# Expert output rows: one eviction and one later store per expert, and the row-placing steps spread over an expert

## The diff under test

`rows_out` becomes one activation over both banks into a buffer `y_row` of 1024 columns, which lies over `yc` and `ysq`. The store, now one transfer of the whole row, moves to a function `rows_store` that is called after `split_hi` of tile 8. `places` is cut into five functions that are called between the blocks of the last even expert (the seventh of eight). The last two steps of it no longer wait for one another, and each raises `rows_placed`.

```diff
+        with nc.sbuf_tensor("y_row", [P, D], F32) as y_row:
+            pass
         yc = sb("yc", [2, SEQ])
         ysq = sb("ysq", [2, SEQ])
...
-            pool.wait_ge(rows_placed, 1)
+            pool.wait_ge(rows_placed, 2)
...
             def rows_out(n):
 
-                for half in range(2):
-                    nc.scalar.activation(y_parts[half], ps[:, 4 + half, :], ACT.Copy).then_inc(m_yhi, 1)
-                    act.wait_ge(m_yhi, n * 2 + (half + 1))
-                    act.dma_start(y_rows[bass.ds(n * P, P), 512 * half:512 * half + 512], y_parts[half]).then_inc(y_landed, 16)
+                nc.scalar.activation(y_row[:, :].rearrange("p (m n) -> p m n", m=2), ps[:, 4:6, :], ACT.Copy).then_inc(m_yhi, 2)
+
+            def rows_store(n):
+
+                act.wait_ge(m_yhi, n * 2 + 2)
+                act.dma_start(y_rows[bass.ds(n * P, P), :], y_row[:, :]).then_inc(y_landed, 16)
...
                 rows_out(n)
                 split_hi(act, T_MOE + 7, g)
                 gate_of(T_MOE + 5, g)
-                for c in range(8, 12):
+                split_hi(act, T_MOE + 8, g)
+                rows_store(n)
+                for c in range(9, 12):
                     split_hi(act, T_MOE + c, g)
...
-                act.wait_ge(y_landed, n * 32 + 32)
+                act.wait_ge(y_landed, n * 16 + 16)
...
+            def last_even_expert(n, g0):
+                first_block(n, g0)
+                plain_block(g0 + 1)
+                rows_of_slots()
+                plain_block(g0 + 2)
+                two_rows()
+                plain_block(g0 + 3)
+                for c in range(2):
+                    gate_of_row(c)
+                    plain_block(g0 + (4 + c))
+                kept_rows()
+                plain_block(g0 + 6)
+                place_rows()
...
-            places()
             with dve.Fori(0, again * (N_EXP // 2) + (N_EXP // 2 - 1)) as pair:
...
-            even_expert(again * N_EXP + (N_EXP - 2), again * (N_EXP * N_MB) + (N_EXP - 2) * N_MB)
+            last_even_expert(again * N_EXP + (N_EXP - 2), again * (N_EXP * N_MB) + (N_EXP - 2) * N_MB)
```

More of the change, by code:

```diff
@@ L200, in build @@
         earlier, bound = lam_mul[:, 1, 1, 0:TT], lam_mul[:, 1, 1, TT:TT + 1]
-        y_parts = [a[:, :, :].rearrange("p j n -> p (j n)") for a in (yc, ysq)]
         kept = [[xn[:, t, :] for t in range(TT)],
@@ L1326, in last_out_lo, with rows_of_slots @@
                                             ALU.subtract).then_inc(m_ylo, 1)
-            def places():
+            def rows_of_slots():
                 link(nc.vector.tensor_scalar(place, slot_of[:, :, 0:N_EXP], P - 0.5, float(N_EXP * P - P), ALU.is_ge, ALU.mult))
@@ L1336, in places, with two_rows @@
                                                     op1=ALU.mult))
+            def two_rows():
                 link(nc.vector.tensor_reduce(pair_row[:, 0, :], place, AX.X, ALU.max))
@@ L1339, in places, with gate_of_row, kept_rows @@
                 link(nc.vector.tensor_tensor(pair_row[:, 1, :], pair_row[:, 1, :], pair_row[:, 0, :], ALU.subtract))
[L1340 to L1343, removed]
+            def gate_of_row(c):
+                link(nc.vector.tensor_tensor(own_gate, place, spread(pair_row[:, c, :], N_EXP), ALU.is_equal))
+                link(nc.vector.tensor_tensor(own_gate, own_gate, eg2, ALU.mult))
+                link(nc.vector.tensor_reduce(pair_gate[:, c, :], own_gate, AX.X, ALU.add))
+            def kept_rows():
                 link(nc.vector.tensor_scalar(bound, count_max, P + 0.5, float(N_EXP * P), ALU.is_gt, ALU.mult))
@@ L1349, in places, with place_rows @@
                 link(nc.vector.tensor_tensor(pair_row[:, 0, :], pair_row[:, 0, :], earlier, ALU.mult))
-                nc.vector.tensor_copy(row_of[:, 1, :], pair_row[:, 1, :])
-                link(nc.vector.tensor_scalar(row_of[:, 0, :], pair_row[:, 0, :], float(P), None, ALU.max))
-                dve.sem_inc(rows_placed, 1)
+            def place_rows():
+                nc.vector.tensor_copy(row_of[:, 1, :], pair_row[:, 1, :]).then_inc(rows_placed, 1)
+                nc.vector.tensor_scalar(row_of[:, 0, :], pair_row[:, 0, :], float(P), None, ALU.max).then_inc(rows_placed, 1)
             def add_kept(c, t):
```

## What the kernel has to compute

```python
def swiglu(h, w_gu, w_down):
    g, u = jnp.split(h @ w_gu, 2, axis=-1)
    return (jax.nn.silu(g) * u) @ w_down

def moe_swiglu(h, router_w, w_gu, w_down):
    ...
    logits = (xf @ router_w).astype(jnp.float32)
    top_val, top_idx = lax.top_k(logits, TOP_K)      # TOP_K = 2 of N_EXPERTS = 8
    gates = jax.nn.softmax(top_val, axis=-1)
    ...
    ys = lax.map(expert_block, (xs, block_e)).reshape(m_rows, d)   # swiglu, D_FF_EXPERT = 3584
    out = jnp.zeros((t, d), jnp.float32).at[row_tok].add(ys.astype(jnp.float32) * row_w[:, None])
```

## The kernel as it stood

| | before |
|---|---|
| time, median of 3 runs | 1494.98 us |
| profiled execution: time / span | 1493.63 us / 1491.8 us |
| TensorE busy | 1451.6 us (97%) |
| VectorE busy | 1187.2 us (80%) |
| ScalarE busy | 1008.9 us (68%) |
| mean granted TensorE clock | 0.989 |
| DMA, mean over the span | 299 GB/s |

### Profiler output for the unedited kernel

The page is one execution under the profiler, slowest core; times in us unless marked ns, Lnnn a source line. Parts: engine busy times, 40 slices in busy tenths (PEclk is TensorE's granted clock), DMA queues, the critical chain, the costliest instruction groups (busy, mean ns, idle before and its releaser), DMA issues. The chain is left out here.

```text
span 1491.8 us, 19220 instructions
## 1 busy us (share of the span) xinstructions
PE 1451.6 (97%) x6703; PEld 1197.0 (80%) x6703; DVE 1187.2 (80%) x974; ACT 1008.9 (68%) x910; POOL 23.7 (2%) x30
## 2 busy tenths in 40 slices
PE   8989999999989899999999999999999999999997
PEld 6868888877877688888888888888888888888875
DVE  6886545557877788888888888888888888888995
ACT  6656344456656677777777777777777777777765
POOL 3000000000000000000000000000000000000100
PEclk9989999999989999999999999999999999999999
DMA  9814555544514699999999999999999999999980
GB/s 352 330 57 168 199 195 174 193 169 152 190 57 170 232 371 376 368 371 371 355 371 375 377 378 369 384 338 379 376 376 373 379 350 369 375 367 381 425 322 29
DMA packets 65806, 445.39 MB, mean 299 GB/s; under 512 B 7586, under 2 KB 7784, under 8 KB 13928
## 3 DMA queue, kind: packets, MB, share of 16 engines
q1 hardware_dynamic: 60328, 431.13, 75.8%
q0 software_dynamic: 2992, 9.50, 1.6%
q10 hardware_dynamic: 2448, 4.26, 0.8%
HBM read 434.90 MB, written 9.96 MB: 298 GB/s over the span
## 5 line engine op out<-in xcount | busy, mean ns | idle before, releaser
L322 DVE TENSOR_TENSOR w_lo<-raw,w_hi 128x2048 fp32r<-128x2048 f32 x409 | 929.1, 2280 | 203.8 <-ACT w_hi L316 203.1
L316 ACT ACTIVATE w_hi<-raw 128x2048 fp32r<-128x2048 f32 x409 | 779.4, 1910 | 287.9 <-PE ps L333 282.8
L331 PE MATMUL ps<-w_hi,x_hi 128*128 128x512 f32 (+1 forms) x1184 | 470.0, 397 | 16.0 <-DVE w_lo L322 6.3
L333 PE MATMUL ps<-w_hi,x_lo 128*128 128x512 f32 (+1 forms) x1184 | 461.0, 389 | 0.0
L332 PE MATMUL ps<-w_lo,x_hi 128*128 128x512 f32 (+1 forms) x1184 | 460.5, 389 | 0.0
L331 PEld LDWEIGHTS ps<-w_hi,x_hi 128*128 128x128 f32 x1184 | 224.4, 189 | 65.1 <-DVE w_lo L322 10.3
L333 PEld LDWEIGHTS ps<-w_hi,x_lo 128*128 128x128 f32 x1184 | 223.9, 189 | 46.9
L332 PEld LDWEIGHTS ps<-w_lo,x_hi 128*128 128x128 f32 x1184 | 224.4, 190 | 42.9
L331 PE MATMUL ps<-w_hi,ff_hi 128*128 128x512 f32 x528 | 205.7, 389 | 1.4 <-DVE ff_lo L1234 1.4
L333 PE MATMUL ps<-w_hi,ff_lo 128*128 128x512 f32 x528 | 205.6, 389 | 0.0
L332 PE MATMUL ps<-w_lo,ff_hi 128*128 128x512 f32 x528 | 205.5, 389 | 0.0
(11 more groups left out here) (268 smaller groups left out, 780.6 us busy)
## 6 DMA issues: line engine op xcount, KB each, us to landing
raw<-moe_w_gu_d SPq DMA_DIRECT2D x224, 1024.0 KB, 6.9
raw<-moe_w_down_d SPq DMA_DIRECT2D x112, 1024.0 KB, 7.3
raw<-ffn_w_gu_d SPq DMA_DIRECT2D x22, 1024.0 KB, 4.7
raw<-w_in_d SPq DMA_DIRECT2D x18, 1024.0 KB, 4.8
raw<-ffn_w_down_d SPq DMA_DIRECT2D x11, 1024.0 KB, 4.7
raw<-w_out_d SPq DMA_DIRECT2D x8, 1024.0 KB, 6.8
raw<-ple_w_gate_d SPq DMA_DIRECT2D x8, 1024.0 KB, 4.9
y_rows<-zeros POOLq DMA_DIRECT2D x1, 4608.0 KB, 38.6
```

The lines of the kernel that those rows point to most:

```text
L316: nc.scalar.activation(w_hi[:, c % SPLIT, 0:w], raw[:, c % RING, 0:w], ACT.Copy).then_inc(hi_ready, 1)
L322: nc.vector.tensor_tensor(w_lo[:, c % SPLIT, 0:w], raw[:, c % RING, 0:w], w_hi[:, c % SPLIT, 0:w].bitcast(F32), ALU.subtract).then_inc(lo_ ...
L331: nc.tensor.matmul(acc, xh, wh, start=start, stop=False)
L333: return nc.tensor.matmul(acc, xl, wh, start=False, stop=stop)
```

## Measured

Faster: a run takes 0.73% less time than it did.

The changed kernel takes 1484.19 us (median of six runs, 1482.48 to 1485.87) against 1495.32 us before (six runs, 1493.73 to 1496.61): a ratio of 0.9927, 95% interval 0.9914 to 0.994.

The account below looks back on a forecast made before the run. TensorE was taken to set the pace, other engines counting only through waits they cause on it. The sum was 1494.98 - 2.6 (placing steps) - 3.3 (expert changes) + 0.3 (charge) = 1489.4 us, range 1486.8 to 1493.2 us.

Parts of the forecast that it names:

- What bounds the kernel: Where the change acts, TensorE sets the pace; shortening ScalarE or VectorE work is worth only the waits it causes on TensorE.
- The placing steps, put at 2.6 us: Start of the expert blocks: moving VectorE's steps starts the low split 4.3 us sooner and saves TensorE's 2.6 us wait.
- the wait would vanish: TensorE's 2.6 us wait for the low split at the start of the expert blocks should go entirely.
- The expert changes, put at 3.3 us: Seven later changes of expert: an earlier ScalarE split removes nearly all of 3.8 us of TensorE waits; 3.3 us taken.
- one of the eight waits belonged to the tail: Of the eight TensorE waits totalling 3.8 us, one may belong to the tail, not to a change of expert.
- The eviction of 1024 columns was put at 1.03 us: ScalarE's single eviction at an expert change takes 1.03 us, estimated between 0.59 us for 512 columns and 1.92 us for 2048.
- the split would move by about 1.3 us: At expert changes ScalarE's next split moves forward about 1.3 us, more than the longest TensorE wait of 0.7 us.
- The 0.68 us in the row of the old split: Within ScalarE's 2.43 us from eviction start to next split, 0.68 us was taken as idle time behind the second store.
- The charge of 0.3 us: Added for the store issued two splits later and VectorE's steps in six pieces of at most about 1.1 us.

## Looking back

### Why the prediction had the direction and missed the size

The main cause of the 11.1 us: TensorE was starved in eight places, once by the placing steps on VectorE and seven times by the two evictions and stores on ScalarE at a change of expert, and each starving cost more than the idle time that its row shows. With marks set at the same instruction in both traces (the start of ScalarE's copy of ff_hi that stands right ahead of an expert's eviction), the placing steps cost 4.48 us and the seven expert changes 5.34 us, 9.82 us together in the two profiled executions. With the placing steps moved alone, the first of these went and the second stayed; with the evictions and the store changed alone, the second went and a gap at the placing steps stayed.

- **What bounds the kernel** was said to be TensorE, with the other engines worth only the waits they cause. That held. ScalarE and VectorE were as busy after as before (within 0.5 us); the span fell by 11.1 us.
- **The placing steps, put at 2.6 us: mis-sized.** They cost 4.48 us in the profiled execution. Matmuls started 2.94 us apart where 0.227 us is the rule, 2.71 us lost; soon after, the granted clock fell to 1.2 GHz and eight matmuls took 1.57 us longer. That the wait would vanish held. The forecast took its size from the row and left out what the wait does to the clock. The fall is not certain for a gap of this size: with only the output-row part made, one execution showed a gap of 2.37 us, no fall, and a cost of 2.58 us. With the steps done twice the gap was 6.07 us, the fall was there, and the cost 8.74 us. With thirteen of the twenty steps left ahead of the loop it was 1.31 us, no fall, and 1.55 us. The two traces without a fall are of the fastest execution of their kernels, so they do not say what is usual.
- **The expert changes, put at 3.3 us: mis-sized.** The mechanism, a late split by ScalarE behind the evictions and stores, was right; the cost was 0.75 us each (4.50 us over six) and 5.3 us for seven. That one of the eight waits belonged to the tail was right too: 0.4 us, before and after. The row of waits counts from the modelled end of the last matmul, 0.39 us after its start, while in the steady stream the next one starts after 0.227 us. That hides 0.16 us of each gap, and the first start behind it is 0.10 us slow: 0.44 us shown, 0.70 us lost. The page "Perfetto Trace Analysis" of the Trainium skill, section "Identifying the Most-Contended Engine", says that the busy share of matmuls is not a good measure of how close TensorE is to its roofline, because they are pipelined; this trace agrees, with records of 0.39 us that start 0.227 us apart.
- **The eviction of 1024 columns was put at 1.03 us** and took 1.02 us. That the split would move by about 1.3 us and so outrun the wait held in kind: it stood 0.91 us behind the eviction's start in place of 2.43 us, 1.52 us sooner. The 0.68 us in the row of the old split was read as idle time behind the second store; it counts from the end of the second eviction (627.52 us) and holds the issue of that store (627.68 us, 0.34 us). But it is not the fused instruction that brought this: two evictions back to back take 1.08 us and leave the stretches as they are. Nor was the late store needed: with the store issued right behind the eviction, TensorE lost 0.14 us over six expert changes, since the split still started 0.71 us sooner than before. What paid is that ScalarE no longer waits for its own eviction and issues a store twice in that place.
- **The charge of 0.3 us** for the store's new place and the spread steps was not due. From the seventh expert's mark at 1218.47 us to 1335.98 us, where the steps now stand, pass 117.51 us, the same as for the third expert (740.85 to 858.35 us, 117.50 us), and TensorE has no wait there. The longest of the pieces, five steps from 1318.89 us on, delays the low split by about 1 us, and it still comes in time:

```profile
1316.69 2.28 DVE L323 TENSOR_TENSOR w_lo<-raw,w_hi 128x2048 fp32r<-128x2048 f32 x1
1318.89 0.15 DVE L1357 TENSOR_SCALAR lam_mul<-small 128x1 f32<-128x1 f32 x1
...
1320.01 2.29 DVE L323 TENSOR_TENSOR w_lo<-raw,w_hi 128x2048 fp32r<-128x2048 f32 x1
```

- **The rest.** With these terms put right the sum is 1494.98 - 4.48 - 5.34 = 1485.2 us, and 1484.19 us was measured. The two profiled executions leave a like amount over, 1.28 us, and there it lies ahead of the first expert's eviction, where both kernels run the same instructions. Over the eight profiled executions of this study that point came at 495.5 to 506.1 us. I take the 1.28 us for chance. The granted clock from 400 to 440 us was 1.00 in the earliest of them and 0.87 in the latest, which goes with it, but what makes it differ is not shown. Two kernels whose traces from the first mark on were those of the changed kernel within 0.1 us (two evictions back to back, and the store right behind the eviction) gained 8.7 and 8.1 us by the medians in another set of runs, so some 1 to 3 of the 11.1 us may not be the change's, though the intervals (9.0 to 12.9 us there, 6.4 to 11.8 and 5.5 to 10.5 us here) overlap.
- **The two parts apart.** The output rows alone gave 5.4 us and the placing steps alone 3.4 us (1.9 to 4.8) by the medians, 8.9 us together against 11.1 us for both. With intervals of about 1.5 to 2 us on each figure the sum and the whole agree, and the traces, 5.34 and 4.48 us, say how it splits in the profiled executions. The kernel with the output rows alone also kept the last two placing steps in their new form, which shortened its gap by 0.34 us. How often the clock falls behind a gap of 2.4 to 2.7 us stays open: one trace shows it and one doesn't.

### What to carry to other kernels

Where matmuls run back to back, read the cost of a wait from start to start of the matmuls around it, less one pitch, and not from the idle time in its row: here 0.60 us for 0.44 us shown, 0.70 us with the slow start behind it, and 0.75 us by the marks. Then look at the granted clock in the few microseconds behind the gap, since a wait can go on costing after it has ended. To compare two kernels, lay marks at the same instruction in both traces and subtract stretches; a difference ahead of the first changed instruction is not the change's.

### What the runs showed of the hardware that was not expected

- The clock fell after TensorE had started again. In the kernel before, the gap ended at 509.91 us, six matmuls ran at the 2.4 GHz pitch, and those from 511.40 us on at about 0.43 us. With the doubled steps the low level was there at the first matmul behind the gap (514.78 us).
- ScalarE's store issue of 0.34 us was free between two ScalarE instructions that start 0.50 us apart with it and without it, and cost 0.8 us right behind the eviction and in front of a split, wait for the eviction included (1.72 us in place of 0.91 us from the eviction's start to the split).
- The weight loads landed in 5.6 us (median, gate-up tiles) in the changed kernel's profile against 6.9 us before, which looked like an effect of fewer store packets (64,653 in place of 65,806). The five other kernels with the same single store and its packets had them in 6.8 to 7.0 us, and the stretch from the second to the eighth mark was the same within 0.14 us: it had no bearing on the time.
